# Sixteen gate tiles multiplied one per S5 block instead of all ahead of the block loop

**Profiler page.** One profiled execution on the slowest core, in us unless ns is written; L12 is line 12 of the kernel. 1 busy time (PEld: TensorE's weight loads), 2 busy tenths in 40 slices (PEclk: granted clock), 3 DMA queues, 4 the chain that ended last, 5 costly groups with the idle time before them and its releaser, 6 DMA issues. The chain is left out here.

```text
span 1414.1 us, 31112 instructions; the slowest of 8 cores (1397.2 to 1414.1 us)
## 1 busy us (share of the span) xinstructions
PE 1054.1 (75%) x10822; PEld 859.8 (61%) x10826; DVE 904.7 (64%) x1996; ACT 583.0 (41%) x1274; POOL 477.1 (34%) x547
## 2 busy tenths in 40 slices
PE   2603988787787788778998949746666577689997
PEld 1202676566565665557666648736655567579996
DVE  5884767466765657564433324799899936557664
ACT  3242354433724364435532224313333327366653
POOL 1593234033131414032323126298888610000000
PEclk9755999789989999899999968766677669789999
DMA  8714130002010120102223338635545337847774
GB/s 240 219 48 145 45 98 16 18 16 67 24 32 16 31 60 17 30 17 75 47 58 68 68 87 250 180 94 137 145 121 151 100 62 219 287 142 250 255 246 139
DMA packets 91113, 152.85 MB, mean 108 GB/s; under 512 B 24400, under 2 KB 60640, under 8 KB 90832
## 3 DMA queue, kind: packets, MB, share of 16 engines
q1 hardware_dynamic: 73408, 144.20, 35.3%
q10 hardware_dynamic: 16896, 5.24, 1.7%
q0 software_dynamic: 656, 1.42, 0.9%
HBM read 136.91 MB, written 13.93 MB: 107 GB/s over the span
## 5 line engine op out<-in xcount | busy, mean ns | idle before, releaser
L284 PE MATMUL bank<-hn,w_pair 128*128 128x396 bf16 (+5 forms) x2112 | 361.9, 321 | 13.3 <-DVE k_ch L1471 6.5
L284 PEld LDWEIGHTS bank<-hn,w_pair 128*128 128x128 bf16 x2112 | 205.4, 102 | 118.2 <-issue 31.1
L260 ACT ACTIVATE w_pair<-w_raw 128x1024 bf16<-128x1024 f32 x156 | 162.6, 1046 | 144.8 <-PE tail_bank L284 30.7
L269 DVE TENSOR_TENSOR w_pair<-w_raw,w_pair 128x1024 bf16<-128x1024 f32 (+1 forms) x113 | 144.1, 1275 | 116.0 <-ACT w_pair L260 113.7
L269 POOL TENSOR_TENSOR w_pair<-w_raw,w_pair 128x1024 bf16<-128x1024 f32 x43 | 91.5, 2128 | 320.9 <-ACT w_pair L260 320.1
L300 PE MATMUL s_banks<-cond_silu,ada_raw 128*128 128x1 f32 x384 | 66.5, 305 | 46.0 <-ACT y_rows L1989 40.6
L300 PEld LDWEIGHTS s_banks<-cond_silu,ada_raw 128*128 128x128 f32 x384 | 65.6, 268 | 49.9 <-issue 49.9
L284 PE MATMUL tail_bank<-hn,w_pair 128*128 128x192 bf16 x1056 | 91.6, 250 | 5.4 <-DVE hn L2366 4.1
L284 PEld LDWEIGHTS tail_bank<-hn,w_pair 128*128 128x128 bf16 x1056 | 88.9, 99 | 8.1 <-issue 7.6
L1471 DVE SCALAR_TENSOR_TENSOR k_ch<-bank,conv_w_t,k_ch 128x128 f32<-128x128 f32 (+1 forms) x256 | 76.4, 353 | 18.1 <-ACT k_ch L1302 12.1
L1898 PE MATMUL s_banks<-u_block,w 128*128 128x137 f32 x256 | 61.3, 430 | 32.9 <-ACT w L1970 30.9
(11 more groups left out here) (391 smaller groups left out, 2226.5 us busy)
## 6 DMA issues: line engine op xcount, KB each, us to landing
w_raw<-in_w_gu SPq DMA_DIRECT2D x44, 512.0 KB, 4.9
w_raw<-in_w_qkvz SPq DMA_DIRECT2D x32, 512.0 KB, 4.2
ada_raw<-in_w_ada SPq DMA_DIRECT2D x24, 512.0 KB, 6.1
ada_raw<-in_w_ada_rows SPq DMA_DIRECT2D x16, 512.0 KB, 6.6
w_raw<-in_w_down SPq DMA_DIRECT2D x16, 512.0 KB, 4.6
u_block<-scratch_u SPq DMA_DIRECT2D x16, 320.0 KB, 5.7
x_t<-in_x SPq DMA_DIRECT2D x8, 560.0 KB, 19.9
scratch_u<-k_ch ACTq DMA_DIRECT2D x16, 272.0 KB, 4.2
```

Of the source, the lines that this page charges most:

```text
L260: act.activation(K.w_pair[:, q % PAIRS, 0, 0:kt, :], K.w_raw[:, q % RAW, 0:kt, :], ACT.Copy).then_inc(K.w_high, 1)
L269: eng.tensor_tensor(K.w_pair[:, q % PAIRS, 1, 0:kt, :], K.w_raw[:, q % RAW, 0:kt, :], K.w_pair[:, q % PAIRS, 0, 0:kt, :], ALU.subtract).th ...
L284: mm = pe.matmul(out, K.w_pair[:, q % PAIRS, w, k, :], x(a, k), start=begin and i == 0, stop=end and i == n - 1)
```

**Old kernel.**

| what | value |
|---|---|
| time, median of 3 runs | 1416.88 us (1413.55 to 1417.42) |
| profiled execution, its own time | 1415.7 us |
| its span | 1414.1 us |
| first instruction of the S5 phase | 830.5 us |
| L2105 starts for blocks 0 to 9 | 895.05, 908.50, 931.40, 951.63, 965.14, 982.57, 996.96, 1015.50, 1029.02, 1046.86 us |
| L2105 of block 15 ends; last `y_block` copy of the phase | 1137.5 us; about 1152.6 us |
| one ScalarE high half of a tile, L260 (mean) | 1046 ns |
| one VectorE low half of a tile, L269 (mean) | 1275 ns |
| busy over the span: PE, DVE, ACT, POOL | 75%, 64%, 41%, 34% |

**Reference program.**

```python
proj = h @ w_in
qkv, z, b_raw, a_raw, u, gate_a, gate_b = split(proj, ...)        # gate_a, gate_b: 1024 columns each
...
ug = u.reshape(bsz, n_tok, S5_G, S5_P)                            # 64 groups of 16 channels
y_f, hf_re, hf_im = s5_direction(ug, ..., reverse=False)          # complex diagonal scan, 64 states
y_r, hb_re, hb_im = s5_direction(ug, ..., reverse=True)
y_s = gelu(y_f + y_r + s5_d * ug)
y_s = y_s * sigmoid(y_s @ w_glu + b_glu)
y_b = y_s @ w_br_b
merged = sigmoid(gate_a) * y_a + sigmoid(gate_b) * y_b
out = merged @ w_out
...
mod = silu(cond) @ w_ada + b_ada                                  # adaLN shifts, scales and gates
```

**Patch.** The prologue loses all gate tiles and starts with the weights and chunk inputs of block 0; block b multiplies gate tile b at the end of its turn on TensorE. ScalarE takes its sigmoid and makes a later tile's high half early in block b + 1, after the scan's decay; VectorE makes the low half in the middle of that block. The four accumulation buffers for gates become one, in PSUM bank 7. Four instead of six adaLN tiles go ahead of the loop, and the loads are ordered to match, one weight tile in each block.

```diff
-ADA_FIRST = 6
+ADA_FIRST = 4
...
-        gate_ps = lambda j: bank[:, j % GB, 0:W]
+        gate_ps = bank[:, 7, 512 - W:512]
@@ sync
                 load_table(0)
                 load_weights(0)
-                for q in range(K.next_load, q0 + 4 + RAW):
-                    load_tile(K, sync, q)
+                load_inputs(0)
                 load_table(1)
                 load_weights(1)
+                sync.dma_start(h0[:, :, :], K.i["s5_h0"]).then_inc(s_h0, 16)
                 for n in range(2):
                     ada_load(K, sync, n, ada_raw)
-                load_inputs(0)
...
                     if b + 4 < NB:
                         load_weights(b + 4)
                         load_table(b + 4)
+                    if b:
+                        load_tile(K, sync, K.next_load)
+                        K.next_load += 1
@@ tensor
-                gates(0, 5)
+                turn_weights(0)
+                chunk_inputs(0)
                 modulation(0, 1)
-                turn_weights(0)
-                gates(5, 8)
-                modulation(1, 2)
-                gates(8, 10)
                 kernel_rows(0)
                 turn_weights(1)
-                gates(10, 13)
-                modulation(2, 4)
-                gates(13, GATES)
-                pe.wait_ge(s_gate, GATES)
-                chunk_inputs(0)
-                modulation(4, ADA_FIRST)
+                modulation(1, ADA_FIRST)
                 for b in range(NB):
                     if b + 1 < NB:
                         chunk_inputs(b + 1)
+                    if b:
+                        pe.wait_ge(s_gate, b)
                     if b >= 2:
                         turn_outputs(b - 2)
...
                         modulation(ada_block(b), ada_block(b + 1))
+                    gate(b)
+                pe.wait_ge(s_gate, NB)
@@ scalar
-                gates(0, 3)
                 signs(1)
-                gates(3, 5)
                 weights(0)
-                gates(5, 10)
                 act.wait_ge(s_d, 32)
                 own_inputs(0)
-                gates(10, GATES)
                 for b in range(NB):
...
                     act.activation(split(decay[:, :, 1:]), ...).then_inc(s_decay, 1)
+                    if b:
+                        gate(b - 1)
+                        split_high(K, act, q0 + b - 1 + PAIRS)
                     act.wait_ge(s_sums, b + 1)
                     swap(swapped[:, :, :], sums[:, :, :, 1]).then_inc(s_swapped, 1)
@@ vector
-                lows(0, 3)
                 table_ready(dve, 0)
                 input_tables(0)
-                lows(3, 7)
                 table_ready(dve, 1)
                 input_tables(1)
-                lows(7, GATES)
...
                     join(b)
+                    if b:
+                        split_low(K, dve, q0 + b - 1 + PAIRS)
                     if b >= 2:
                         take_outputs(b - 2)
```

More of the change, by code:

```diff
@@ L1764, in _ @@
                 load_weights(0)
-                for q in range(K.next_load, q0 + 4 + RAW):
-                    load_tile(K, sync, q)
+                load_inputs(0)
                 load_table(1)
                 load_weights(1)
+                sync.dma_start(h0[:, :, :], K.i["s5_h0"]).then_inc(s_h0, 16)
                 for n in range(2):
                     ada_load(K, sync, n, ada_raw)
-                load_inputs(0)
-                sync.dma_start(h0[:, :, :], K.i["s5_h0"]).then_inc(s_h0, 16)
-                for q in range(max(K.next_load, q0 + 4 + RAW), q0 + 9 + RAW):
-                    load_tile(K, sync, q)
                 load_table(2)
@@ L1779, in _ @@
                     ada_load(K, sync, n, ada_raw)
-                for q in range(q0 + 9 + RAW, q0 + GATES + RAW):
-                    load_tile(K, sync, q)
-                K.next_load = q0 + GATES + RAW
                 load_table(3)
@@ L1923, in turn_outputs, with gate @@
                     pe.transpose(bank[:, 7, P:2 * P], y_rows[:, :], K.ident[:, :]).then_inc(s_y, 1)
[L1925 to L1929, removed]
-                gates(0, 5)
+                def gate(j):
+                    multiply(K, pe, q0 + j, gate_ps, lambda a, k: K.hn[:, a, k, WIN0 + HALO:WIN0 + HALO + W]).then_inc(K.tile_done, 1)
+                turn_weights(0)
+                chunk_inputs(0)
                 modulation(0, 1)
-                turn_weights(0)
-                gates(5, 8)
-                modulation(1, 2)
-                gates(8, 10)
                 kernel_rows(0)
                 turn_weights(1)
-                gates(10, 13)
-                modulation(2, 4)
-                gates(13, GATES)
-                pe.wait_ge(s_gate, GATES)
-                chunk_inputs(0)
-                modulation(4, ADA_FIRST)
+                modulation(1, ADA_FIRST)
                 for b in range(NB):
@@ L1955, in _ @@
                         outputs(b - 1)
-                        if b + 1 < NB:
-                            pe.wait_ge(s_ytc, b)
+                        pe.wait_ge(s_ytc, b)
                     if b + 1 < NB:
                         modulation(ada_block(b), ada_block(b + 1))
+                    gate(b)
+                pe.wait_ge(s_gate, NB)
                 turn_outputs(NB - 2)
@@ L2005, in own_inputs, with gate @@
                     act.activation(ub[:, :, U5 - 1], ub[:, :, NCW], ACT.Copy, scale=last).then_inc(s_first, 1)
[L2007 to L2011, removed]
+                def gate(j):
+                    act.wait_ge(K.tile_done, q0 + j + 1)
+                    act.activation(K.gates[:, j, :], gate_ps, ACT.Sigmoid).then_inc(s_gate, 1)
                 signs(0)
-                gates(0, 3)
                 signs(1)
-                gates(3, 5)
                 weights(0)
-                gates(5, 10)
                 act.wait_ge(s_d, 32)
                 own_inputs(0)
-                gates(10, GATES)
                 for b in range(NB):
@@ L2044, in _ @@
                         output_rows(b - 1)
+                gate(NB - 1)
+                split_high(K, act, q0 + NB - 1 + PAIRS)
                 output_rows(NB - 1)
@@ L2079, in join @@
                     dve.scalar_tensor_tensor(out=now, in0=strip_eye[:, :], scalar=skip[:, b:b + 1], in1=now, op0=ALU.mult, op1=ALU.add).then_inc(s_kj, 1)
-                def lows(first, end):
-                    for j in range(first, end):
-                        split_low(K, dve, q0 + j + PAIRS)
-                lows(0, 3)
                 table_ready(dve, 0)
                 input_tables(0)
-                lows(3, 7)
                 table_ready(dve, 1)
                 input_tables(1)
-                lows(7, GATES)
                 dve.wait_ge(s_zero, 1)
@@ L2145, in _ @@
                 states(NB - 1)
+                split_low(K, dve, q0 + NB - 1 + PAIRS)
                 take_outputs(NB - 2)
```

**Effect.** Slower: a run takes 1.1% more time than it did.

The change makes the kernel slower: 1430.75 us (median of 8 runs, 1427.49 to 1436.16) beside 1416.42 us for the kernel before (8 runs), a ratio of 1.0106 with a 95% interval of 1.0089 to 1.0122, or 14.3 us. In some executions of either kernel the cores of one die run at a lower clock and take some per cent longer; the ratios and intervals in this document leave such executions out.

What follows compares the result with a forecast made beforehand. The prediction took the loop to be bound by the TensorE-ScalarE ring in some blocks and by nearly full VectorE in others. From 1417 us, -31 (prologue) + 31 (blocks) + 3 (end) gave 1420 us, range 1402 to 1438.

Steps and rivals of the forecast that it cites:

- The prologue: Ahead of the loop: without gate tiles block 0's products start 40 us earlier, of which about 31 us are left at the steady loop.
- The block: In the loop: the mean block goes from 15.9 to about 18.3 us, 2.4 more, over 13 blocks 31 us.
- the ring: Loop dependence between TensorE and ScalarE: gate matmuls, sigmoid and high half delay swapped sums and weights; blocks it bounds grow 3 to 5 us.
- The low half on VectorE: In the loop, VectorE busy 30.00 of 32 us: the low half adds 1.3 us to each block, 1.3 to 2 where VectorE bounds.
- The way to the other side: Rival: ScalarE's wait falls into VectorE's input-table time, only the low half counts, 13 times 1.5 us, near 1408 us; faster 0.35.
- The end of the phase: After the last block: the last gate and its split add some 3 us.
- The part behind the phase: From the phase's end to the core's end: no term in the sum, taken as unchanged.
- The sum: Whole kernel: 1417 - 31 + 31 + 3 = 1420 us; slower 0.48, within 0.3% 0.17, faster 0.35.
- The two large terms: About 31 us gained ahead of the steady loop, and 31 us lost over 13 longer blocks.

**Why the prediction was right in its direction and where its sizes were off.**

The main cause of the measured outcome: the sigmoid of the gate tile was put early in ScalarE's turn, so ScalarE stands still until TensorE has finished the adaLN product and the 24 gate matmuls (79.7 us of standing over twelve blocks on the slowest core), and the swapped sums, the weights for the next chunk inputs and, behind them, the turned outputs all come late. VectorE's waits grew by 1.79 us a block, and putting ScalarE's read further back took 1.30 of these away. The loop and its end together cost 49.6 us, and only 29.3 us of the gain ahead of them were left to set against it. With the sigmoid and the high half moved behind those copies, and the low half moved to the end of VectorE's block, all of the work kept, the kernel went from a ratio of 1.0106 to 0.9961 of the kernel before, 20.5 us less. With only one eighth of VectorE's low half in the loop and the order kept it stayed at 1.0081 and its blocks at 18.4 us, so VectorE's added work was not what bound them in this order. The order is not the whole cost: with it mended the blocks took 17.03 us, still 1.8 more than before. Of these, 0.8 went when most of the low half was left out as well; for the rest a wait of TensorE for the sigmoid is the likely cause, which no run removed.

The Trainium skill, in "PSUM — Partial Sum Buffer", section "Engine vs sequencer instructions", says that the queues of ScalarE, VectorE and GpSimd are strict FIFO. The trace agrees: in one block the sums were ready at 1093.1 us while ScalarE stood idle, and it swapped them only at 1099.27, behind the sigmoid that waited until 1097.96 and the high half.

Point by point:

- **The prologue.** It was said that the first products of block 0 would come 40 us earlier and that 31 us of it would be left when the steady loop begins. Measured: 38.8 us, and 29.3 us left at block 3. The reason given, the load for GpSimd's block 3 that queues behind the Toeplitz store, is in the trace (13.64 us of wait on the slowest core), and it fits in size: GpSimd's start on block 3 came 30.1 us earlier. No run moved this load by itself. Right in mechanism and size. The sixteen gate tiles had cost a little more than the 2.3 us each that were said, 2.44 us in the mean.
- **The block.** It was said that TensorE's gate tile and ScalarE's place in line lengthen the ring between the two engines (adaLN product, gate tile, sigmoid and high half, weights, next chunk inputs) and that the mean block grows by 2.4 us to 18.3. The mechanism was right: with ScalarE's read moved back, or with 3 matmuls instead of 24, the block fell to 17.0 us. But the growth was 3.15 us and not 2.4, and the loop cost 37.9 us instead of 31. That the level of 18.3 us was met (18.34) is luck: the mean block before was taken as 15.9 from blocks 3 to 9 of one core, it is 15.19 from block 3 to block 15 over all cores, and this error made up for the growth that was too small. One reason for the larger growth may be that a gate tile took 3.30 us in the loop in the mean, where it took 2.44 ahead of it.
- **The low half on VectorE.** It was said to add itself to each block, with 1.3 us and more in the blocks that VectorE bounds. This step was wrong for the changed kernel. With the ring longer than VectorE's work it added nothing that could be measured to the block: taking most of it away left the block at 18.4 us and turned 0.8 us of work into waiting. It counts only with the ring out of the way, where the same cut gained 0.8 us a block.
- **The way to the other side.** As a rival it was said that ScalarE's wait might fall into time in which VectorE makes its input tables, so that only the low half would count. That holds in about half of the blocks: VectorE waited for the swapped sums in 4 to 6 of 12. In the others the wait shows, and so this way did not come about.
- **The end of the phase.** It was said to cost 3 us. It cost 11.7: the last block has nothing to overlap with, so it pays the ring (6.11 us of VectorE's wait) and then one more gate tile of 4.00 us with sigmoid, high half and low half in front of the last outputs. This is the step that failed by most, in relation to its size.
- **The part behind the phase.** It was taken as unchanged. It got 6.5 us shorter, because the loads, one in each block, had gone two tiles further by the end of the phase (six tiles of the next group instead of four, on every core). The kernel before with just these two tiles asked for earlier had its last part fall from 255.7 to 247.5 us.
- **The sum.** Said: -31 + 31 + 3 = +3 us. Measured by stages: -29.3 + 37.9 + 11.7 - 6.5 = +13.8 us. The time forecast, 1420 us, was 10.8 us short. The two large terms had the right mechanism, but their sum was said to be zero and the small ones were each off by 6 to 9 us, in part cancelling. The forecast of +3 us was smaller than these errors, so that its sign was right is in part luck; it gave slower only 0.48.

**What to carry to other kernels.**

When work is spread over a pipelined loop, place its consumer by when its input is ready, not by where the queue seems free: a read that costs 0.33 us made an in-order engine stand for 79.7 us in twelve blocks, and moving it, with the copy and the low half that belong to it, won 20.5 us with all of the work kept. Price the last turn of the loop by itself, since there nothing overlaps the ring (11.7 us here, nearly as much as the growth of four blocks). Compare pipelines by the mean period over many turns and read it from the same marks in both traces: two consecutive blocks of the kernel before took 13.5 and 17.4 us, and the six blocks that the forecast was read from gave a period that was 0.7 us too long, 8 us over the twelve blocks.

**What was not expected of the hardware.**

The same 24 gate matmuls took 2.15 us in one block and 4.00 in another of the same core, and the 16 adaLN matmuls 1.92 and 3.55. The granted clock (the third number from the end) during a short and a long gate tile was 1.00 and 0.50, that is 2.4 and 1.2 GHz:

```profile
890.70:892.90 2.20, 2.17 (x26) 1.94 (x25) 2.20 (x9) 0.00 (x0) 0.00 (x0) 1.00 0.65 159
1093.80:1097.90 4.10, 4.07 (x25) 3.49 (x25) 2.83 (x6) 0.00 (x0) 0.78 (x3) 0.50 0.99 289
```

Both levels occur in the loop of both kernels, and with the gate tiles added the mean hardly rose (0.70 before in one stretch of 200 us, 0.72 after, on the same core). Ahead of the loop, in the kernel before, the gate tiles took 2.44 us in the mean of 16 tiles and 8 cores (a few of them 4.0), in the loop 3.30.

The two products behind the scan took 0.63 us of VectorE in one block and 2.29 in another, in which GpSimd was at its own products of 128x576 all the while:

```profile
1085.90 2.67 POOL L1843 TENSOR_TENSOR cc<-c_signed,s_records 128x576 f32<-128x576 f32 x2
1086.48 2.29 DVE L2126 TENSOR_TENSOR pq<-g_scan,s_records 128x192 f32<-128x192 f32 x2
...
1107.10 0.63 DVE L2126 TENSOR_TENSOR pq<-g_scan,s_records 128x192 f32<-128x192 f32 x2
```

The Trainium skill, in "SBUF — State Buffer", section "SBUF: two separate sides", calls the port pair that VectorE and GpSimd share an exclusive lock held for a whole instruction, taken by a VectorE instruction with two SBUF inputs against a GpSimd instruction that reads SBUF. The two products agree with that. On every core they took over 2 us in 5 or 6 of 16 blocks before, in 1 to 4 after, and in none with the read moved back. So part of VectorE's busy time in such a loop is waiting, and a high busy share in one stretch does not say that added work will add itself to the period.
